# Four plain slabs in place of five in three feed-forwards, x's pieces ahead of the evacuation, and a longer run of products of ones at the start

## The edit

Behind the first feed-forward (`first` is true only for that one) there are four plain slabs, not five, so the first seven slab is slab 4. `vector_x(s, 0)` and `scalar_x(s, 0)` stand ahead of the evacuation of plain slab s, and the seven low parts of x are spread over slab 2 alone (four, then three), where slabs 2 and 3 had five and two. The norm's product comes after chunk 3 of the first slab, not after chunk 5 (`NORM_AT`). In the last slab of a projection, and in the second half's deep slabs, the rounding of the next x comes ahead of the rounding of weights. The products of ones at the start are 20, not 12 (`WARM`).

```diff
@@ class Project, scalar (vector alike, with finish and low)
-            if (s or not self.first) and not (self.split_later and s == len(self.slabs) - 1):
+            last, more = s == len(self.slabs) - 1, s or not self.first
+            if more and not last:
                 self.k.high(act, self.g0 + s + 2)
             if self.jobs[s]:
                 r.evac.scalar(self.k, act, self.jobs[s], len(self.jobs[s]) - 1, i)
+            if more and last and not self.split_later:
+                self.k.high(act, self.g0 + s + 2)
@@ class LoadX
-    WARM = 12
+    WARM = 20
@@ class Ffn
-    NORM_AT = 5
+    NORM_AT = 3
-        self.plain, self.x_from = (6, 1) if first else (5, 0)
+        self.plain, self.x_from = (6, 1) if first else (4, 0)
@@ class Ffn, scalar
+            if not self.first:
+                self.scalar_x(act, s, 0)
             if slab.kind == "plain":
                 act.wait_ge(k.bank_free, slab.jobs[0].n + 1)
                 a = self.hidden(slab.j, F32)[0]
                 k.nc.scalar.activation(a, a, ACT.Silu).then_inc(k.act_done, 1)
+            if slab.kind == "deep" and slab.j[1]:
+                act.wait_ge(k.bank_free, slab.jobs[0].n + 1)
+                self.next_x.scalar(act, slab.j[0])
             if ahead is None:
                 if self.more(s):
                     k.high(act, slab.g + 2)
...
-            self.scalar_x(act, s, 0)
+            if self.first:
+                self.scalar_x(act, s, 0)
@@ class Ffn, vector
+            if not self.first:
+                self.vector_x(dve, s, 0)
             if slab.kind == "plain":
                 for job, to in zip(slab.jobs, self.hidden(slab.j, F32)):
...
-            self.vector_x(dve, s, 0)
+                if slab.j[1]:
+                    self.next_x.vector(dve, slab.j[0])
+            if self.first:
+                self.vector_x(dve, s, 0)
             if ahead is not None:
                 self.vector_sums(dve, ahead)
             elif self.more(s):
                 k.low(dve, slab.g + 2)
@@ class Ffn, vector_x
-        rest = {(2, 0): ((self.A11, 1), (self.S3, 4)), (2, 1): ((self.S1, 5), (self.S2, 6), (self.A12, 2)),
-                (3, 0): ((self.S4, 3), (self.A22, 7))}
+        if self.first:
+            rest = {(2, 0): ((self.A11, 1), (self.S3, 4)), (2, 1): ((self.S1, 5), (self.S2, 6), (self.A12, 2)),
+                    (3, 0): ((self.S4, 3), (self.A22, 7))}
+        else:
+            rest = {(2, 0): ((self.A11, 1), (self.A12, 2), (self.S4, 3), (self.S3, 4)),
+                    (2, 1): ((self.S1, 5), (self.S2, 6), (self.A22, 7))}
```

More of the change, by code:

```diff
@@ L700, in vector @@
                 r.evac.finish(k, dve, self.jobs[s], len(self.jobs[s]) - 1, i)
+            if more and last and not self.split_later:
+                k.low(dve, self.g0 + s + 2)
     def tensor(self, pe):
@@ L3430, in scalar @@
                 k.nc.scalar.activation(self.hidden(slab.j)[0], self.hidden(slab.j, F32)[1], ACT.Copy).then_inc(k.hh_ready, 1)
-            elif slab.j[1]:
-                act.wait_ge(k.bank_free, slab.jobs[0].n + 1)
-                self.next_x.scalar(act, slab.j[0])
             self.scalar_x(act, s, 1)
@@ L3541, in vector @@
                 nc.vector.tensor_tensor(hl, product, hh.bitcast(F32), ALU.subtract).then_inc(k.hl_ready, 1)
-            elif slab.j[1]:
-                self.next_x.vector(dve, slab.j[0])
             if now is not None:
```

## The program it belongs to

```python
D_MODEL, SEQ, D_FF, DEPTH = 1024, 512, 2816, 2
def rms_norm(x, gain, eps=RMS_EPS):
    xf = x.astype(F32)
    y = xf * lax.rsqrt(jnp.mean(xf * xf, axis=-1, keepdims=True) + eps)
    return (y * gain.astype(F32)).astype(x.dtype)

def swiglu_ffn(x, w_in, w_out):
    gate, up = jnp.split(x @ w_in, 2, axis=-1)
    return (jax.nn.silu(gate) * up) @ w_out

for l in range(DEPTH):
    h = h + 0.5 * swiglu_ffn(rms_norm(h, ffn1_norm[l]), ffn1_w_in[l], ffn1_w_out[l])
    h = h + hybrid_mixer(...)
    h = h + memory_cross_attention(...)
    h = h + 0.5 * swiglu_ffn(rms_norm(h, ffn2_norm[l]), ffn2_w_in[l], ffn2_w_out[l])
```

## Baseline

| | before |
|---|---|
| time, median of 3 | 3072.54 us (3072.42 to 3076.57) |
| the profiled execution | 3071.89 us, span 3070.1 us |
| TensorE busy | 3037.7 us (99%) |
| VectorE busy | 1990.5 us (65%) |
| ScalarE busy | 1498.1 us (49%) |
| share of TensorE in the chain that ended last | 92% |

### Profiler output for the unedited kernel

One profiled execution on the slowest core, in us unless ns is written; L12 is line 12 of the kernel. 1 busy time (PEld: TensorE's weight loads), 2 busy tenths in 40 slices (PEclk: granted clock), 3 DMA queues, 4 the chain that ended last, 5 costly groups with the idle time before them and its releaser, 6 DMA issues.

```text
span 3070.1 us, 45342 instructions
## 1 busy us (share of the span) xinstructions
PE 3037.7 (99%) x19178; PEld 2603.2 (85%) x19178; DVE 1990.5 (65%) x2741; ACT 1498.1 (49%) x2083; POOL 150.3 (5%) x158
## 2 busy tenths in 40 slices
PE   9999999999999999999999999999999999999999
PEld 7999887888789998989887788789998886888777
DVE  7667439855584866758447855576675568554774
ACT  5444436553453544435335653454444558454673
POOL 0000000300000000000000200000000006000150
PEclk9999999999999999999999999999999999999999
DMA  4232321132122322232221122122222220222202
GB/s 158 99 115 99 115 72 66 43 124 83 69 97 90 112 97 102 97 116 96 104 83 69 56 85 109 55 96 97 109 98 101 94 83 29 81 104 83 83 31 88
DMA packets 49545, 275.29 MB, mean 90 GB/s; under 512 B 5312, under 2 KB 8896, under 8 KB 26304
## 3 DMA queue, kind: packets, MB, share of 16 engines
q1 hardware_dynamic: 49344, 272.40, 25.1%
HBM read 270.28 MB, written 2.10 MB: 89 GB/s over the span
## 4 chain that ended last, share of the span: by engine, by line
PE 92%; DVE 5%; ACT 2%; issue 1%; DMA 0%; POOL 0%; DVEq 0%; SPq 0%; ACTq 0%; POOLq 0%
PE banks L346 61%; PE banks L3365 22%; PE banks L2612 1%; PE banks L2653 1%; ACT weights L2993 1%; DVE weights L3041 1%; PE banks L1682 1%; PE banks L1832 1%; PE banks L1648 0%; PE banks L1668 0%; ACT slab_hi L314 0%; DVE weights_turned L3062 0%; PE banks L1845 0%; PE banks L3784 0%; PE banks L1703 0%
## 5 line engine op out<-in xcount | busy, mean ns | idle before, releaser
L314 ACT ACTIVATE slab_hi<-slab_raw 128x2048 fp32r<-128x2048 f32 (+2 forms) x207 | 351.7, 1699 | 638.9 <-PE banks L346 615.0
L346 PE MATMUL banks<-x_hi,slab_hi 128*128 128x512 f32 x1488 | 589.1, 396 | 2.5 <-DVE x_lo L433 2.1
L346 PE MATMUL banks<-x_hi,slab_lo 128*128 128x512 f32 x1488 | 580.2, 390 | 0.0
L346 PE MATMUL banks<-x_lo,slab_hi 128*128 128x512 f32 x1488 | 580.0, 390 | 0.0
L321 DVE TENSOR_TENSOR slab_lo<-slab_raw,slab_hi 128x2048 fp32r<-128x2048 f32 (+2 forms) x203 | 409.6, 2018 | 181.6 <-ACT slab_hi L314 181.4
L3365 PE MATMUL banks<-x_blocks_hi,x_area_parts 128*128 128x256 f32 x1736 | 399.4, 280 | 0.0
L346 PE MATMUL banks<-hidden_parts,slab_hi 128*128 128x512 f32 x1280 | 394.3, 389 | 0.0
L346 PEld LDWEIGHTS banks<-x_hi,slab_hi 128*128 128x128 f32 x1488 | 279.7, 188 | 67.9 <-issue 8.7
L346 PEld LDWEIGHTS banks<-x_lo,slab_hi 128*128 128x128 f32 x1488 | 279.9, 188 | 59.5 <-issue 2.9
L346 PEld LDWEIGHTS banks<-x_hi,slab_lo 128*128 128x128 f32 x1488 | 279.6, 188 | 58.9
L3365 PE MATMUL banks<-x_blocks_hi,slab_lo 128*128 128x256 f32 x1072 | 299.2, 279 | 0.0
(11 more groups left out here) (458 smaller groups left out, 5466.0 us busy)
## 6 DMA issues: line engine op xcount, KB each, us to landing
slab_raw<-slabs SPq DMA_DIRECT2D x195, 1024.0 KB, 4.8
slab_raw<-slabs SPq DMA_DIRECT2D x64, 704.0 KB, 4.0
slab_raw<-slabs SPq DMA_DIRECT2D x16, 640.0 KB, 3.8
h<-xT SPq DMA_DIRECT2D x8, 256.0 KB, 5.8
memory<-memT SPq DMA_DIRECT2D x2, 1024.0 KB, 5.4
out<-h SPq DMA_DIRECT2D x7, 256.0 KB, 4.9
constants<-con SPq DMA_DIRECT2D x1, 1284.5 KB, 9.8
slab_raw<-slabs SPq DMA_DIRECT2D x4, 256.0 KB, 5.2
```

The lines of the kernel that those rows point to most:

```text
L314: self.nc.scalar.activation(self.wh[:, g % self.HIGHS, 0:w], self.raw[:, g % self.RAWS, 0:w], ACT.Copy).then_inc(self.hi_ready, 1)
L346: mm = self.nc.tensor.matmul(out, left[a], right[c], start=start and n == 0, stop=stop and n == 2)
```

## Expected

TensorE, busy 99%, was taken to set the end nearly everywhere. Per feed-forward -0.9 + 3.2 + 2, some +4.3 us, made +13 us in all; about 1.5 us saved at the start; forecast 3084 us, between 3069 and 3093.

## On the chip

The kernel needs nearly the same time, 0.26% more.

| | before | changed | ratio, 95% interval |
|---|---|---|---|
| median of 11 runs each | 3072.36 us (3070.80 to 3076.57) | 3080.73 us (3077.14 to 3083.70) | 1.0026, 1.0018 to 1.0035 |
| profiled execution, span | 3070.1 us | 3082.0 us | |
| ScalarE / VectorE / TensorE busy in it | 1498.1 / 1990.5 / 3037.7 us | 1504.6 / 2005.5 / 3039.9 us | |

The changed kernel is 8.4 us, 0.26%, slower. Its profiled execution is the slowest of the eleven: in a mixer, from 1779 to 1786 us, its granted clock averages 0.55 where the kernel before has 1.00, and there it loses 3 us. The median run is 3 us shorter, so it has probably kept its clock there; no trace of it shows this.

What follows compares the result with a forecast made beforehand.

Steps and rivals of the forecast that it cites:

- The saving on TensorE: In three feed-forwards, turning one plain slab into a seven slab saves TensorE 0.9 us each, 2.8 us in all.
- The wait at the entry: Before the first seven slab of each of three feed-forwards, TensorE stands about 3.2 us for VectorE.
- a lag of 4.2 us: Ahead of the first seven slab, VectorE loses 10.9 us of time but only some 5 us of work, leaving 4.2 us.
- The lag behind the entry: In the first seven slab and the next, additions in the banks come late, about 2 us more per feed-forward.
- The start: At the kernel's start, twenty products of ones cover TensorE's 2 us idle time, saving about 1.5 us over 11 matmuls.
- The order of x and evacuation: Ahead of the first seven slab, reordering and the earlier norm give back about 1 us of VectorE's lag.
- The strongest way to the other side: VectorE fills its 4 us idle time; savings of 2.8 and 1.5 us give 3068 us; over 0.2% faster: 0.05.

## Afterwards

### Why the prediction was right, and where its sizes were off

The forecast was 3084 us: a gain at the start, and in three feed-forwards a loss that comes from TensorE standing for VectorE. The changed kernel took 3080.73 us, with that loss in all three. The terms of the sum were partly off, in both directions.

**The main cause.** The change takes 10.9 us of TensorE's time away from ahead of the first block-product slab, in three feed-forwards, and VectorE needed that time. TensorE then stands 2.9 us at each entry, and loses about another 1.3 to 1.5 us in that slab, against 0.9 us that the cheaper slab saves: 3.3 to 3.5 us lost in each of three feed-forwards, and 1.0 us won at the start. That is 9 us in the trace, and the medians differ by 8.4 us. It was shown from both sides: with 1.5 us of VectorE's work left out ahead of each entry, the wait there fell from 2.9 to 1.4 us and the kernel from 3080.73 to 3074.24 us, 2 us more than three times 1.5 us make up; with 2.8 us of useless products added on TensorE at the same place, the kernel took 3080.28 us, no more than without them. With the smaller number of plain slabs alone put into the kernel before, it took 3081.21 us.

**The saving on TensorE**, 0.9 us for each slab turned, was right by the pace of the two kinds of slab (10.9 and 10.0 us), and is inside the net loss.

**The wait at the entry** was forecast at 3.2 us and measured at 2.9. Two terms behind it were wrong, and their errors cancel. The forecast took a lag of 4.2 us and had the earlier norm and the new order give back 1 us. They gave back nothing: 47.5 us from the first product to the first block-product slab with either order. That the sum still came near was luck: the lag itself was smaller. From TensorE's first product to the end of its last low part it takes 53.7 us with five plain slabs and 47.4 us with four, so 6.4 us went with the slab, where the forecast had counted some 5 us of work. Most of the rest is idle time in that stretch of the kernel before, which the forecast had counted as full: 0.26 us ahead of its last low part, and

```profile
882.88 0.69 DVE L3523 TENSOR_TENSOR hidden<-banks,rstd 128x512 f32<-128x512 f32 x1 [0.51 <-PE banks L346]
...
889.79 0.69 DVE L3541 TENSOR_TENSOR hidden_parts<-hidden,hidden_parts 128x512 fp32r<-128x512 f32 x1 [0.70 <-ACT hidden_parts L3430]
```

**The lag behind the entry** was forecast at about 2 us and measured at 1.3 to 1.5. It takes two forms. Either TensorE waits for the first addition in the banks (1.0 to 1.1 us idle, 1.3 to 1.4 us between two starts), or its granted clock falls to 0.50 behind the stop, it works more slowly for 3.4 us, and the addition comes in time. The two are not added to each other, since VectorE sets the pace in both: 118.80 us for the first half with the low clock, 118.58 and 118.59 us with the wait. This term, taken three times, is the largest part of the forecast's excess of about 3 us.

**The start** was forecast at 1.5 us and brought 1.0. The mechanism held: twenty products of ones end 0.2 us before the first real one, the granted clock stays at 1.00, and 18 matmuls run in 3.96 us where there were 11. But TensorE, now earlier, meets the sum of squares before VectorE has it, and waits 0.61 us there. The forecast had followed the gain to the next matmuls only, not to the next wait. From the first real product to the second half's input slabs it is 177.8 us before and 177.1 us in the changed kernel, and 176.5 us in the execution with useless products added at the entries, which has no such wait: there the clock's part is 1.3 us, near the forecast. In that execution, however, the products of ones ran right up to the first real one and that started at 8.47 us, not at 7.81, so the start won no more in all. In the changed kernel 0.3 of the 1.0 us is that the first real product came so much earlier, as it did (7.79 us) with four plain slabs alone and the old run of ones.

**The order of x and evacuation** was counted, with the earlier norm, as a gain of about 1 us. With four plain slabs it gained nothing, and with five it makes a new wait: with five plain slabs and all else of the change, in each of the three feed-forwards the first addition came 1.3 us late. That kernel took 3075.14 us, a ratio of 1.0008 to the kernel before with an interval that holds 1, so a cost in time is not shown. Pieces of x that wait for nothing now stand ahead of the evacuation; ScalarE gets its silu later, hence its rounding of the next weights, and VectorE stands for those (2.8, 2.3 and 1.9 us in three slabs, where the kernel before stands for none). The Trainium skill, "TensorE: Matmul & The Clock Gate", section "Architectural detail: the array is 16× 32×32, not 1× 128×128", says that the queues of ScalarE and VectorE are strictly first in, first out. The changed kernel's trace agrees: VectorE idles 2.79 us at a split of weights while the next row of x, for which everything is there, stands behind it in its list.

**The strongest way to the other side**, that VectorE fills its idle time and keeps up, fails on the same point. It has such time in the plain slabs, but it is time spent at a wait in the middle of its list, and to use it the list would need another order. The order that was chosen moved the waits and did not shorten the list: 47.4 us to the end of the last low part with either. Whether some other order would keep up was not tried.

### What to carry to other kernels

Before time is taken from the engine that is busy 99%, ask what the others do in that time: an engine busy 65% over the span can be without slack in just that stretch, and the stretch decides. Ready work put ahead of an evacuation delays whoever needs the evacuated value, and what they produce comes back as a wait; fill an engine's list where it waits, not where it works. And when two losses stem from the same late engine, such as a wait and a lowered clock behind it, they overlap: count the late engine's delay once.

### What was not expected of the hardware

The block products ran at two paces. In one execution, that with five plain slabs and the new order, the same 456 matmuls behind the late addition took these times in the second, the third and the fourth feed-forward (chain that ended last: start us, us, what):

```profile
901.21 54.25 PE banks L3371 x456
...
1246.30 52.70 PE banks L3371 x456
...
2072.45 52.71 PE banks L3371 x456
```

That is 0.1190 us a matmul in the second and 0.1156 us in the other two, with the granted clock at 1.00, and the 1.5 us made good the whole wait there. In the kernel before all three feed-forwards ran at 0.119 us, and so did those of the changed kernel that did not meet the low clock; the other three experiments each had one of three at the quicker pace, in all of them after a stop of TensorE. What chooses the pace stays open.

The granted clock also fell to 0.50 after some stops of 2.9 us and not after others: in one of three entries in the changed kernel, and in three of three with four plain slabs alone.
